# The scan's first eight steps with gating and pooled tiles mixed, and other buffers and load times for initial states

## The edit

The filler table, the order of ScalarE's copies, the place of `d` (now in buffers that the scan has freed), the three `ftile` buffers (now one tensor, which also holds the initial states of slot 1), and the order and waits of the state loads are changed. Steps 0 and 1 get two `su` tiles each, steps 2 to 7 `su` and `d`, step 7 also `ya` 0 to 3, step 8 `ya` 4 to 7. The scan holds 11 pairs instead of 10.

```diff
+        ftiles = sb("ftiles", [128, 3 * 512])
+        ftile = [ftiles[:, i * 512:(i + 1) * 512] for i in range(3)]
...
+        cin1 = [ftiles[:, i * 516:(i + 1) * 516].rearrange("p (h e) -> p h e", h=4) for i in range(2)]
...
-        d_fm = aview(2, "p (g t) -> p g t", g=4)
+        def d_fm(g, h):
+            return FREED[g][1][:, h * 512:(h + 1) * 512]
...
         FILL = [[[], []] for _ in range(2 * NJ)]
-        for k in range(4):
-            FILL[k][0].append(("d", 2 * k))
-            FILL[k][1].append(("d", 2 * k + 1))
-            FILL[5 + k][0].append(("su", 2 * k))
-            FILL[5 + k][1].append(("su", 2 * k + 1))
-        for t in range(NT):
-            FILL[4][t // 4].append(("ya", t))
+        for s, first, second in ((0, [("su", 0)], [("su", 1)]), (1, [("su", 2)], [("su", 3)]), (2, [("su", 4)], [("d", 0)]),
+                                 (3, [("d", 1)], [("su", 5)]), (4, [("d", 2), ("d", 3)], [("d", 4)]), (5, [("su", 6)], [("d", 5)]),
+                                 (6, [("su", 7)], [("d", 6)]), (7, [("d", 7)], [("ya", t) for t in range(4)])):
+            FILL[s][0].extend(first)
+            FILL[s][1].extend(second)
+        for t in range(4, NT):
+            FILL[8][0].append(("ya", t))
         n = 0
-        for s in range(9, 16):
-            for k in ((0, 1) if s % 2 == 0 else (1,)):
+        for s in range(8, 16):
+            for k in ((0, 1) if s % 2 == 0 and s > 8 else (1,)):
                 FILL[s][k].append(("pair", n))
                 n += 1
...
                 if i < 3:
-                    q.wait_ge(a_ssq.at(l, 7))
+                    q.wait_ge(d_cs.at(l, 1))
...
                 if st == "su" and i % 2:
-                    q.wait_ge(p_ya.at(l, 7))
                     copies(l, "su", p_su, fm(su_fm), (i,))
                 elif st == "d":
-                    copies(l, "d", p_d, lambda i: d_fm[:, i // 2, half(i % 2)], (i,))
+                    q.wait_ge(p_nd.at(l, FREED[i // 2][0]))
+                    copies(l, "d", p_d, lambda i: d_fm(i // 2, i % 2), (i,))
...
-                        q.wait_ge(cin_ld[dr].at(l, slot))
+                        q.wait_ge(cin1_ld[dr].at(l) if slot == 1 else cin_ld[dr].at(l, max(slot - 1, 0)))
...
-                for slot in range(4):
-                    for dr in range(2):
-                        if slot == 0:
-                            if l:
-                                q.wait_ge(d_cs.at(l - 1, 4 + dr))
-                        else:
-                            q.wait_ge(d_cd.at(l, dr) if slot == 1 else d_cs.at(l, (slot - 2) * 2 + dr))
...
+                for dr in range(2):
+                    if l:
+                        q.wait_ge(d_cs.at(l - 1, 4 + dr))
+                    state_in(0, dr, cin[dr][:], cin_ld[dr])
+                q.wait_ge(a_ssq.at(l, 7))
+                for dr in range(2):
+                    state_in(1, dr, cin1[dr], cin1_ld[dr])
+                for dr in range(2):
+                    q.wait_ge(d_cd.at(l, dr))
+                    state_in(2, dr, cin[dr][:], cin_ld[dr])
...
+                for dr in range(2):
+                    state_out(0, dr)
+                for dr in range(2):
+                    state_out(1, dr)
+                for dr in range(2):
+                    q.wait_ge(d_cs.at(l, 2 + dr))
+                    state_in(3, dr, cin[dr][:], cin_ld[dr])
...
```

More of the change, by code:

```diff
@@ L191, in build_program @@
         gml_rep = sb("gml_rep", [128, 512])
-        ftile = [sb(f"ftile{i}", [128, 512]) for i in range(3)]
+        ftiles = sb("ftiles", [128, 3 * 512])
+        ftile = [ftiles[:, i * 512:(i + 1) * 512] for i in range(3)]
         tmp_b = [sb(f"tmpb{i}", [128, 512], BF16) for i in range(2)]
@@ L220, in build_program @@
         rs_t = [Cout[:].rearrange("p g e -> p (g e)")[:, i * 512:(i + 1) * 512] for i in range(2)]
-        sq_t = [f[:].bitcast(BF16)[:, i * 512:(i + 1) * 512] for f in ftile for i in range(2)]
+        sq_t = [f.bitcast(BF16)[:, i * 512:(i + 1) * 512] for f in ftile for i in range(2)]
         sq_t += [Cd_bf[:].rearrange("p g e -> p (g e)")[:, i * 512:(i + 1) * 512] for i in range(2)]
@@ L285, in build_program @@
                 ("kt", 3), ("v", 5), ("v", 7), ("kt", 5), ("kt", 7)]
-        A_EV += [(st, i) for st, step in (("xp", 2), ("d", 1), ("ya", 1), ("su", 2), ("yc", 2)) for i in range(step - 1, 8, step)]
+        A_EV += [("xp", i) for i in (1, 3, 5, 7)]
+        A_EV += [("su", 1), ("su", 3), ("d", 0), ("d", 1), ("su", 5), ("d", 2), ("d", 3), ("d", 4), ("d", 5), ("su", 7), ("d", 6), ("d", 7)]
+        A_EV += [("ya", i) for i in range(8)] + [("yc", i) for i in (1, 3, 5, 7)]
         consts = sig("consts", step=16)
@@ L294, in build_program @@
         bg_ld, bsgu_ld, gml_ld = (sig(n, per=1, step=16) for n in ("bg_ld", "bsgu_ld", "gml_ld"))
-        cin_ld = [sig(f"cin_ld{i}", per=4, step=16) for i in range(2)]
+        cin_ld = [sig(f"cin_ld{i}", per=3, step=16) for i in range(2)]
+        cin1_ld = [sig(f"cin1_ld{i}", per=1, step=16) for i in range(2)]
         c_st = [sig(f"c_st{i}", per=4, step=16) for i in range(2)]
@@ L680, in branch_a @@
                 q.wait_ge(ev(l, "d", i))
-                mm(ps, wpool[:, i // 2, :], d_fm[:, i // 2, half(i % 2)]).then_inc(p_ya.sem, 1)
+                mm(ps, wpool[:, i // 2, :], d_fm(i // 2, i % 2)).then_inc(p_ya.sem, 1)
             def pair(l, i):
@@ L943, in sigmoid @@
                 if i < 3:
-                    q.wait_ge(a_ssq.at(l, 7))
+                    q.wait_ge(d_cs.at(l, 1))
                 else:
                     q.wait_ge(d_pm.at(l, i - 3) if i - 3 < 16 else d_acc.at(l, i - 3 - 16))
-                act(ftile[i % 3][:], bank("gate", l, i), AF.Sigmoid).then_inc(a_sg.sem, 1)
+                act(ftile[i % 3], bank("gate", l, i), AF.Sigmoid).then_inc(a_sg.sem, 1)
             def fill(l, st, i):
                 if st == "su" and i % 2:
-                    q.wait_ge(p_ya.at(l, 7))
                     copies(l, "su", p_su, fm(su_fm), (i,))
                 elif st == "d":
-                    copies(l, "d", p_d, lambda i: d_fm[:, i // 2, half(i % 2)], (i,))
+                    q.wait_ge(p_nd.at(l, FREED[i // 2][0]))
+                    copies(l, "d", p_d, lambda i: d_fm(i // 2, i % 2), (i,))
                 elif st == "ya":
@@ L1012, in _ @@
                             q.wait_ge(a_ssq.at(l, t + k - 2))
-                        act(ftile[k][:], bank("sv", l, t + k), AF.Square, accum_out=ssq[:, t + k:t + k + 1]).then_inc(a_ssq.sem, 1)
+                        act(ftile[k], bank("sv", l, t + k), AF.Square, accum_out=ssq[:, t + k:t + k + 1]).then_inc(a_ssq.sem, 1)
                     q.wait_ge(a_ssq.at(l, t + 1))
@@ L1295, in decayed @@
                             q.wait_ge(a_co.at(l, (slot - 1) * 2 + dr))
-                            stt(C[:, ds, :], C[:, ds, :], keepS[:, slot:slot + 1], cin[dr][:], ALU.mult, ALU.add).then_inc(d_cs.sem, 1)
+                            stt(C[:, ds, :], C[:, ds, :], keepS[:, slot:slot + 1], cin1[dr] if slot == 1 else cin[dr][:], ALU.mult, ALU.add).then_inc(d_cs.sem, 1)
                             q.wait_ge(d_cs.at(l, (slot - 1) * 2 + dr))
@@ L1346, in pair @@
                         q.wait_ge(p_ya.at(l, 7))
-                        tt(acc(a), bank("br", l, i), sg[:], ALU.mult).then_inc(d_pm.sem, 1)
+                        tt(acc(a), bank("br", l, i), sg, ALU.mult).then_inc(d_pm.sem, 1)
                         return
-                    tt(sg[:], bank("br", l, i), sg[:], ALU.mult).then_inc(d_pm.sem, 1)
+                    tt(sg, bank("br", l, i), sg, ALU.mult).then_inc(d_pm.sem, 1)
                     q.wait_ge(d_pm.at(l, i))
@@ L1353, in pair @@
                     dst = acc(a) if r == 1 else merged[:, a // 2, half(a % 2)]
-                    tt(dst, acc(a), sg[:], ALU.add).then_inc(d_acc.sem, 1)
+                    tt(dst, acc(a), sg, ALU.add).then_inc(d_acc.sem, 1)
                 def fill(st, i):
                     if st == "su" and i % 2 == 0:
-                        q.wait_ge(p_ya.at(l, 7))
                         copies(l, "su", p_su, fm(su_fm), (i,))
@@ L1536, in _ @@
                 s_.dma_start(out=gml_rep[:], in_=g_mlstm[l, :].partition_broadcast(128)).then_inc(gml_ld.sem, 16)
-                for slot in range(4):
-                    for dr in range(2):
-                        if slot == 0:
-                            if l:
-                                q.wait_ge(d_cs.at(l - 1, 4 + dr))
-                        else:
-                            q.wait_ge(d_cd.at(l, dr) if slot == 1 else d_cs.at(l, (slot - 2) * 2 + dr))
[L1544 to L1548, removed]
-                        for dr in range(2):
-                            q.wait_ge(a_co.at(l, (slot - 1) * 2 + dr))
-                            s_.dma_start(out=c_out[l, slot - 1, dr].rearrange("p (h c) -> p h c", h=4), in_=Cout[:, dr * 4:dr * 4 + 4, :]).then_inc(c_st[dr].sem, 16)
@@ L1552, in _, with state_in, state_out @@
-                for dr in range(2):
```

(16 more changed lines are left out.)

## What the kernel has to compute

```python
def trunk_layer(x, cond, ...):
    u = rmsnorm(x, g_norm1) * (1 + sc1) + sh1
    xp, su, sv, q, k, v, o_pre, gate_pre, br_pre = jnp.split(u @ w_in, points, axis=-1)
    y_a = pool_branch(xp, w_pool, pool_scale, grid)   # d = pooled - xp; y_a = (d @ w_pool) * pool_scale
    y_b = sgu_branch(su, sv, g_sgu, w_sgu, b_sgu)     # su * (w_sgu @ rmsnorm(sv) + b)
    y_c, ... = mlstm_branch(q, k, v, ...)             # scan over chunks in both directions, state C
    branches = jnp.einsum('btrc,rcd->btrd', ys, w_branch)
    merged = jnp.sum(jax.nn.sigmoid(br_pre) * branches, axis=2)
    x = x + gt1 * (merged @ w_out)
    ...
```

## Baseline

| what | before |
|---|---|
| time, median of 3 runs | 2260.96 us (2260.34 to 2261.91) |
| the profiled execution's own time | 2256.15 us |
| its span, slowest core | 2254.6 us (cores 2240.9 to 2254.6) |
| TensorE (PE) busy | 2123.4 us, 94% |
| VectorE (DVE) busy | 1004.1 us, 45% |
| ScalarE (ACT) busy | 757.7 us, 34% |
| granted TensorE clock, mean of each core | 0.980 to 0.983 |
| software DMA queue (weights), share of 16 engines | 53.9% |
| chain that ended last: PE, DVE, DMA | 82%, 6%, 4% |

### Its profile

How to read it: one execution, slowest core, us unless ns; L and a number is a source line. 1 busy time by engine, 2 the same in 40 slices (tenths; PEclk the granted TensorE clock), 3 DMA queues, 4 the chain that set the end, 5 groups by cost and what they waited for, 6 DMA issues and landing times.

```text
span 2254.6 us, 35464 instructions; the slowest of 8 cores (2240.9 to 2254.6 us)
## 1 busy us (share of the span) xinstructions
PE 2123.4 (94%) x12226; PEld 1048.5 (47%) x12452; DVE 1004.1 (45%) x2036; ACT 757.7 (34%) x1511; POOL 220.3 (10%) x420
## 2 busy tenths in 40 slices
PE   3798998999999999999999899899999999999998
PEld 3454453444455444444445444344445544444445
DVE  0377664321138785421136767432023877542113
ACT  0544423430235432531044452343023543253102
POOL 1010110111101000011101100011110100000100
PEclk7899999999999999999999999999999999999999
DMA  9437695788626544499823844468862564435601
GB/s 192 76 109 146 121 170 99 117 145 145 114 66 134 111 81 88 69 157 155 137 51 96 168 87 86 72 108 141 151 120 55 131 125 75 75 54 88 103 20 75
DMA packets 74796, 243.14 MB, mean 108 GB/s; under 512 B 10112, under 2 KB 11648, under 8 KB 74624
## 3 DMA queue, kind: packets, MB, share of 16 engines
q0 software_dynamic: 59904, 213.02, 53.9%
q1 hardware_dynamic: 14720, 27.85, 4.1%
HBM read 422.31 MB, written 12.65 MB: 193 GB/s over the span
## 4 chain that ended last, share of the span: by engine, by line
PE 82%; DVE 6%; DMA 4%; issue 4%; ACT 2%; SPq 1%; DVEq 0%; ACTq 0%
PE psum L596 82%; DMA s_cin<-cinit 3%; DVE s_C L1110 3%; DMA s_arena<-x 1%; DVE s_ftile L1110 1%; ACT s_u_fm L885 1%; DVE s_arena L1117 0%; ACT s_Cout L885 0%; DVE s_C L1113 0%; SPq L1519 0%; DVE s_x_fm L1113 0%; DVE s_arena L1110 0%; ACT s_ftile L885 0%; ACT s_Cd_bf L885 0%; DVEq L93 0%
## 5 line engine op out<-in xcount | busy, mean ns | idle before, releaser
L596 PE MATMUL psum<-s_u_fm,s_wslot 128*128 128x512 bf16 x4239 | 986.9, 383 | 31.7 <-ACT s_u_fm L885 25.5
L596 PEld LDWEIGHTS psum<-s_u_fm,s_wslot 128*128 128x128 bf16 x4352 | 421.8, 99 | 516.4 <-issue 46.9
L596 PE MATMUL psum<-s_arena,s_wslot 128*128 128x512 bf16 x1998 | 476.3, 380 | 11.3 <-DVE s_arena L1110 8.1
L596 PEld LDWEIGHTS psum<-s_arena,s_wslot 128*128 128x128 bf16 x2048 | 199.6, 98 | 250.0 <-issue 15.6
L1113 DVE SCALAR_TENSOR_TENSOR s_x_fm<-psum,s_modfm,s_x_fm 128x512 f32<-128x512 f32 x128 | 96.0, 750 | 423.1 <-PE psum L596 423.0
L885 ACT ACTIVATE s_ftile<-psum 128x512 f32<-128x512 f32 x224 | 133.7, 597 | 362.2 <-PE psum L596 354.2
L885 ACT ACTIVATE s_tmpb<-psum 128x512 bf16<-128x512 f32 x256 | 152.1, 596 | 281.7 <-PE psum L596 280.5
L596 PE MATMUL psum<-s_wslot,s_u_fm 128*128 128x512 bf16 x996 | 229.2, 379 | 1.5
L885 ACT ACTIVATE s_arena<-psum 128x512 bf16<-128x512 f32 (+1 forms) x180 | 105.6, 594 | 209.5 <-PE psum L596 208.5
L885 ACT ACTIVATE s_ftile<-s_x_fm 128x512 bf16<-128x512 f32 x108 | 64.3, 621 | 316.9 <-DVE s_x_fm L1113 316.9
L596 PEld LDWEIGHTS psum<-s_wslot,s_u_fm 128*128 128x128 bf16 x1024 | 98.2, 98 | 108.3
(11 more groups left out here) (125 smaller groups left out, 1719.6 us busy)
## 6 DMA issues: line engine op xcount, KB each, us to landing
s_wslot<-w_in POOLq DMA_DIRECT2D x104, 512.0 KB, 8.2
s_wslot<-w_ff POOLq DMA_DIRECT2D x104, 512.0 KB, 7.0
s_wslot<-w_ada POOLq DMA_DIRECT2D x96, 512.0 KB, 9.9
s_wslot<-poolm POOLq DMA_DIRECT2D x36, 512.0 KB, 4.6
s_wslot<-w_branch POOLq DMA_DIRECT2D x24, 512.0 KB, 9.5
s_arena<-w_ff POOLq DMA_DIRECT2D x24, 512.0 KB, 13.8
s_cin<-cinit SPq DMA_DIRECT2D x32, 258.0 KB, 13.9
c_out<-s_Cout SPq DMA_DIRECT2D x32, 258.0 KB, 8.5
```

The lines of the kernel that those rows point to most:

```text
L596: return t_.matmul(out, lhsT=lhsT, rhs=rhs, start=start, stop=stop)
```

## Timing with the edit

New time over old: 0.9941, so faster.

The change made the kernel faster by 0.59%: the ratio to the kernel before is 0.9941, with a 95% interval of 0.992 to 0.9963. On the 2260.34 us of the kernel before, that is about 13 us, or a time of some 2247 us. (Of the changed kernel's five timed executions the comparison uses two, 2246.22 and 2246.83 us; in the other three the cores of one die ran at a lower granted clock.)

A forecast was written before the change was run, and what follows sets the result against it. The prediction took TensorE to be stalled in the scan by a chain through VectorE. Saving 19 us and giving back 4 made net 15 us, forecast 2245 us, with 2235 to 2255 eight times in ten.

The forecast's parts named there:

- Where it acts: In each layer's scan, TensorE is stalled by a chain through VectorE, idling 6.8 us in layer 2, about 27 over four layers.
- The change closes 4.8 of the 6.8 us: In each layer's scan, mixed fillers and earlier state loads leave 2 us of TensorE's idle time, saving 19 us in all.
- The late state costs its wait of 2.74 us: In layer 2's scan, a state load 2.74 us late makes TensorE wait 2.8 us for VectorE's read-out; the wait should vanish.
- One pair more in the scan: Before head outputs are scaled, the normaliser's logarithm and exponential fall one pair later, costing 1 us per layer, 4 in all.
- The strongest way to a slower kernel: In the scan, pool matrices hold weight slots into step 7; late weights cost TensorE some 6 us per layer: 2270 us; slower 0.05.

## Afterwards

### Why the prediction was right

The forecast was 2245 us, 2235 to 2255: some 19 us saved in the scan, 4 us given back. The measured time is some 2247 us, 13 us less than before. The net was right, but of the steps only two were, and luck had a part. On the mean core of the profiled executions the scan saved 12.2 us and the whole change 6.5 us, not 19 and 15. The time is that of the slowest core, and the late state with the falls of the clock behind it, which the sum priced too low, was worst on some of the slowest: on core 6 the scan saved 18 us. That made up for gaps that the fillers did not close.

**The main cause of the outcome** is that the initial state of slot 2 no longer lands late. In the kernel before, VectorE waited for late states in 46 places, 8.3 us on the mean core (4.16 us at once on core 2 in layer 2), TensorE stood idle behind it, and its granted clock fell to half in 23 of the 32 scans. With the new loads alone, the old fillers kept, the falls were gone and the waits down to 0.7 us, the scan took 12.7 us less on the mean core and the kernel 2239 us, 21 us less than before. With the new fillers alone the state also came in time and the kernel took 2248.4 us. The two parts remove one and the same wait.

- *Where it acts: the chain through VectorE in the scan.* Right: all but 0.5 us of the saving lies there, 12.2 us on the mean core from the scan's first update to the first head output.
- *The change closes 4.8 of the 6.8 us that TensorE idles in 40 us of a layer's scan, in part by covering the short pooled tiles with gating tiles; four layers make 19 us.* Wrong. On the core that the 6.8 us were read from, 4.6 us stay in the same stretch, so that 2.2 us went. Over the four layers its scans became 3.9, 4.7, 1.9 and 2.3 us shorter, and the first two had a fall of the clock before. What the fillers save at the pooled tiles they spend again: 5.6 us on a wait for ScalarE's state copy, which stands behind a 1.28 us table load that the extra pair brings into step 8, besides small waits. With that sigmoid behind the copy, the kernel was some 3 us faster (the intervals overlap; the scan in the trace was 3.5 us shorter). On top of the loads the fillers gain nothing in the scan (425.8 against 425.3 us) and cost some 8 us of the kernel's time (2247 against 2239 us; the two intervals touch).
- *The late state costs its wait of 2.74 us, and no more.* This is the term that was mis-sized the other way. The sum priced only idle time, and only by one core, on which layer 2 happened to have no fall of the clock. On core 2 the same late state cost 2.33 us of idleness and then 1.74 us of slow matmuls. 23 such falls over eight cores, at that price, are 5 us on the mean core (an estimate), and four of them, as on core 6, are 7 us. That surplus filled part of the place of the idle time that stayed.
- *One pair more in the scan gives 1 us per layer back, through the normaliser.* Right in cause and size: the stretch of the head outputs grew by 3.9 us in four layers, 4 were forecast, and with the normaliser one pair earlier 3.3 of them were gone.
- *The strongest way to a slower kernel, late weights.* It came true in a small size. The kernel before never has TensorE waiting for a weight slot; the changed kernel does on five of eight cores, for 0.6 to 4.2 us in the whole execution, not 6 us per layer. With the new fillers alone it waits on seven cores, with the new loads alone on one, for 0.8 us, so the waits come with the fillers; that the pool matrices' later release is the reason was not tried. On core 2, in layer 0, a gate's weights came 3.18 us late, and the clock fell there too: from 318 to 320 us it was granted 0.50, and seven matmuls took 2.79 us. This row is TensorE's timeline there:

```profile
318.47 2.79 PE L603 MATMUL psum<-s_u_fm,s_wslot 128*128 128x512 bf16 x7 [3.18 <-DMA s_wslot<-w_in]
```

The Trainium skill, page "ScalarE: Activation LUTs", section "What ACT_TABLE_LOAD costs", gives 1283 ns for a table load and about 1380 ns more for a drain with every switch of sets. The trace agrees with the first, at 1.28 us; of the second it shows nothing behind the load, for the sigmoid starts at 1270.16, 0.01 us after the load's end.

What stays open: why the fillers alone let the state land in 7.1 instead of 16.3 us was read from the issue times of the weights and not tried; why the clock fell after some waits and not after others of the same length; and the part of the kernel outside the scan and the head outputs is 2.3 us longer with the change, most of it in the first layer, where the late weights and a fall of the clock stand, which was not taken apart further.

### What to carry to other kernels

When a change has two parts, ask whether both remove the same wait: here each alone took 12 us out of the scan, both together 12 us as well, and the simpler part alone was the faster kernel. The late transfer here was issued when its buffer came free, right among a burst of large loads; a second buffer that let it start before the burst (2.7 us to land instead of 16.3) was worth 21 us by itself, the reordering of the work around it 12 us. And price a stall of TensorE with the clock beside it, on more than one core: the same late load cost one core its wait, and another the wait and 1.7 us of half speed.

### What the runs showed of the hardware

A stall in the middle of a busy kernel can be followed by a fall of TensorE's granted clock to 0.50, and not always: on core 2 it came after 2.33 us of idleness in layer 2, while on core 1 a wait of 2.8 us in the same layer was followed by none. In the kernel before, 31 of the 32 scans have one wait of TensorE of 2.3 to 2.9 us, and 23 of these have the fall; with the new loads alone neither such a wait nor a fall is left. One state load of 258 KB took 2.7 us when it was issued ahead of the weight loads, and 16.3 us when it was issued among eight of them, with the DMA engines' busy share near 1.
